# Differential attention in another order: light and heavy query tiles alternate step by step

### Which function is being tuned?

```python
q, k, v = jnp.split(h @ w_in, 3, axis=-1)          # q, k with rotary; two 64-wide maps per head
def block(qp, qb):                                  # one tile of 128 queries
    s = jnp.einsum('bqhcd,bkhcd->bhcqk', qb, k_all).astype(jnp.float32)
    s = jnp.where((qp // CHUNK)[:, None] >= kchunk[None, :], s, NEG_INF)
    p = jax.nn.softmax(s, axis=-1)
    a = (p[:, :, 0] - lam * p[:, :, 1]).astype(v_all.dtype)
    return jnp.einsum('bhqk,bkhd->bqhd', a, v_all)
o = _rmsnorm(o, subln_g) * (1.0 - lam_init)         # per head of 128
out = o.reshape(B, T, DIFF_W) @ w_out
```

### What was edited?

The steps alternate: tile 0 with tile 2 for all heads, then tile 1 with tile 3. Even steps (banks 0, 1) are light, odd steps (banks 2, 3) heavy. GpSimd's order of tiles becomes 4, 0, 2, 1, 3 (`TILE_END`), the counts that engines wait for follow it, and VectorE's multiplies stand at j = 13 (tile 4), 22 (tile 0), 27 (tile 2) and 34, behind the last output (tile 1). The rows of the small sums are shared by tiles 0 and 1, and by 2 and 3. ScalarE's first square head of tile 3 waits until GpSimd is done with tile 1. In the changed file lines from the list of steps on have numbers higher by 6 to 10.

```diff
@@
 
         def pe_turn_y(pe, j):
             t, b = Y_TURN[j]
-            pe.wait_ge(tok_ready, READY["yO"] + (t + 1) % NT + 1)
+            pe.wait_ge(tok_ready, READY["yO"] + TILE_END.index(t) + 1)
             if j == 0:
                 pe.wait_ge(p_done, 2 * NSTEP)
             elif j == 1:
@@
 
 
             if odd:
-                return [(i * NH + h, i, h) for i in range(NP) for h in range(NH)]
+                order = [(2 * e + i, h) for i in (0, 1) for h in range(NH) for e in (0, 1)]
+                return [(n, i, h) for n, (i, h) in enumerate(order)]
             return [(h * NP + i, i, h) for h in range(NH) for i in range(NP)]
 
         NSTEP = NP * NH
+        TILE_END = [NT - 1, 0, 2, 1, 3]
+
+        def o_after(t, heads):
+            return NSTEP + 1 + [(i, h) for _, i, h in steps(1)].index((t, heads - 1))
+
         BEHIND = (3, 2)
 
         def sc_bank(n, odd):
@@
 
                 if odd and j == 13:
                     dve_subnorm(dve, NP)
-                if odd and j > 10 and j % NH == 6:
-                    dve_subnorm(dve, j // NH - 1)
+                if odd and j in (22, 27):
+                    dve_subnorm(dve, (0, 2)[j == 27])
+                if odd and j == NSTEP + d:
+                    dve_subnorm(dve, 1)
 
         def norm_row(t):
-            return t % 2 if t < NP else 2
+            return t // 2 if t < NP else 2
 
         LAST_HEADS = 2
 
@@
 
             heads = NH - LAST_HEADS if t == NP - 1 else NH
             if t < NP:
-                pool.wait_ge(o_done, NSTEP + t * NH + heads)
+                pool.wait_ge(o_done, o_after(t, heads))
             else:
                 pool.wait_ge(sot_done, 2)
             sq = scratch[:, 0:heads * P].rearrange("p (h d) -> p h d", d=P)
@@
         def act_square_head(act, t, h):
 
             row = norm_row(t)
-            act.wait_ge(o_done, NSTEP + t * NH + h + 1)
+            if h == NH - LAST_HEADS:
+                act.wait_ge(srs_done, TILE_END.index(1) + 1)
+            act.wait_ge(o_done, o_after(t, h + 1))
             at0 = h * P
             sq = nc.scalar.activation(scratch[:, at0:at0 + P], tok[:, t, h * P:(h + 1) * P], ACT.Square,
                                       accum_out=s_ss[:, row, h:h + 1])
@@
 
         def pool_subnorm(pool):
             for k in range(NT):
-                row = norm_row((k + NP) % NT)
-                pool_squares(pool, (k + NP) % NT)
+                row = norm_row(TILE_END[k])
+                pool_squares(pool, TILE_END[k])
                 if k == NT - 1:
                     pool.wait_ge(sq_done, 1)
                 nc.gpsimd.tensor_scalar(s_ss[:, row, :], s_ss[:, row, :], 1.0 / P, EPS, ALU.mult, ALU.add).then_inc(gs, 1)
@@
                 nc.gpsimd.tensor_tensor(s_rs[:, row, :], s_ss[:, row, :], nhalf.to_broadcast([P, NH]), ALU.pow).then_inc(srs_done, 1)
 
         def dve_subnorm(dve, t):
-            k = (t + 1) % NT
+            k = TILE_END.index(t)
             dve.wait_ge(srs_done, k + 1)
             heads = tok[:, t, :].rearrange("p (h d) -> p h d", d=P)
             nc.vector.tensor_tensor(heads, heads, s_rs[:, norm_row(t), :].unsqueeze(2).to_broadcast([P, NH, P]),
```

### Where does the old version spend its time?

How to read it: one execution, slowest core, us unless ns; L and a number is a source line. 1 busy time by engine, 2 the same in 40 slices (tenths; PEclk the granted TensorE clock), 3 DMA queues, 4 the chain that set the end, 5 groups by cost and what they waited for, 6 DMA issues and landing times.

```text
span 2512.8 us, 37247 instructions
## 1 busy us (share of the span) xinstructions
PE 2431.2 (97%) x13811; PEld 2153.1 (86%) x13811; DVE 1656.5 (66%) x2730; ACT 1169.1 (47%) x2111; POOL 146.8 (6%) x217
## 2 busy tenths in 40 slices
PE   7999999999999999999999999999999899999998
PEld 5999987887777899988789998877878678999887
DVE  6777647667666877755687775574246868777545
ACT  4454435334345455534544554453223654545444
POOL 1000001100002000000100000010001410000000
PEclk9999999999999999999999999999997999999999
DMA  4333334412303233333533333343344043333345
GB/s 133 99 84 85 104 131 158 124 50 77 111 17 125 78 85 85 85 126 132 161 84 85 85 85 123 129 159 101 114 122 125 10 143 84 85 85 85 109 134 176
DMA packets 260290, 261.89 MB, mean 104 GB/s; under 512 B 25695, under 2 KB 214127, under 8 KB 260128
## 3 DMA queue, kind: packets, MB, share of 16 engines
q1 hardware_dynamic: 255376, 243.83, 32.1%
q0 software_dynamic: 4464, 14.80, 1.7%
q10 hardware_dynamic: 288, 1.10, 0.1%
HBM read 249.11 MB, written 10.58 MB: 103 GB/s over the span
## 4 chain that ended last, share of the span: by engine, by line
PE 82%; DVE 10%; ACT 3%; issue 2%; DMA 2%; POOL 1%; SPq 0%; DVEq 0%; ACTq 0%
PE ps L984 13%; PE ps L986 13%; PE ps L985 13%; PE ps L1042 5%; PE ps L1043 5%; PE ps L1044 5%; PE ps L1455 2%; PE ps L1101 2%; PE ps L1457 2%; PE ps L1456 2%; PE ps L1103 2%; PE ps L1102 2%; PE ps L977 2%; PE ps L2036 1%; PE ps L1973 1%
## 5 line engine op out<-in xcount | busy, mean ns | idle before, releaser
L984 PE MATMUL ps<-xb,w_all 128*128 128x320 f32 x2176 | 673.7, 310 | 8.9 <-ACT scratch L717 6.5
L985 PE MATMUL ps<-xb,w_all 128*128 128x320 f32 x2176 | 673.1, 309 | 0.0
L986 PE MATMUL ps<-xb,w_all 128*128 128x320 f32 x2176 | 673.0, 309 | 0.0
L545 DVE TENSOR_TENSOR w_all<-raw,w_all 128x1024 fp32r<-128x1024 f32 (+1 forms) x204 | 208.2, 1020 | 356.0 <-ACT w_all L555 196.8
L984 PEld LDWEIGHTS ps<-xb,w_all 128*128 128x128 f32 x2176 | 409.0, 188 | 11.8 <-issue 11.8
L986 PEld LDWEIGHTS ps<-xb,w_all 128*128 128x128 f32 x2176 | 409.1, 188 | 0.0
L985 PEld LDWEIGHTS ps<-xb,w_all 128*128 128x128 f32 x2176 | 409.0, 188 | 0.0
L539 ACT ACTIVATE w_all<-raw 128x1024 fp32r<-128x1024 f32 (+1 forms) x204 | 182.6, 895 | 429.6 <-PE ps L1044 237.3
L648 DVE TENSOR_TENSOR w_all<-raw,w_all 128x512 fp32r<-128x512 f32 x364 | 251.5, 691 | 144.4 <-ACT w_all L641 143.6
L641 ACT ACTIVATE w_all<-raw 128x512 fp32r<-128x512 f32 x364 | 229.3, 630 | 182.2 <-PE ps L986 139.2
L1042 PE MATMUL ps<-w_all 128*128 128x512 f32 x528 | 205.9, 390 | 0.9 <-DVE w_all L560 0.9
(11 more groups left out here) (379 smaller groups left out, 4195.8 us busy)
## 6 DMA issues: line engine op xcount, KB each, us to landing
raw<-in_w_ffn_out SPq DMA_DIRECT2D x176, 512.0 KB, 3.3
raw<-in_w_ffn_in SPq DMA_DIRECT2D x120, 512.0 KB, 4.6
gain<-in_w_ffn_in SPq DMA_DIRECT2D x56, 512.0 KB, 4.3
raw<-in_w_in_odd SPq DMA_DIRECT2D x56, 256.0 KB, 2.7
raw<-in_w_out_even SPq DMA_DIRECT2D x16, 512.0 KB, 3.4
raw<-in_w_out_odd SPq DMA_DIRECT2D x16, 512.0 KB, 3.5
gain<-in_norm_g POOLq DMA_DIRECT2D x12, 512.0 KB, 6.6
raw<-in_w_in_even SPq DMA_DIRECT2D x24, 256.0 KB, 2.6
```

Source lines behind the costliest of these rows:

```text
L545: return nc.vector.tensor_tensor(lo, raw[:, RAW[u][0], 0:n], hi.bitcast(F32), ALU.subtract)
L984: nc.tensor.matmul(dst, wl, xh[:, k, :], start=fresh and k == 0, stop=False, skip_group_check=True)
L985: nc.tensor.matmul(dst, wh, xl[:, k, :], start=False, stop=False, skip_group_check=True)
L986: mm = nc.tensor.matmul(dst, wh, xh[:, k, :], start=False, stop=(k == HK - 1), skip_group_check=True)
```

### How fast was the old version?

| | |
|---|---|
| Median of 3 runs | 2512.81 us (2512.09 to 2513.04) |
| Profiled execution, its own time | 2514.61 us |
| Its span | 2512.8 us |
| Busy: TensorE, VectorE, ScalarE, GpSimd | 97%, 66%, 47%, 6% of the span |
| Prompt attention of the odd layer | from about 1923 to 2009 us of the span |

### What happened to the run time?

About level: a run takes 0.35% more time than it did.

The changed kernel took 2522.14 us (median of 9 runs, 2517.51 to 2524.82) against 2512.81 us before (9 runs in the same series): ratio 1.0035, 95% interval 1.0025 to 1.0045, thus **9.3 us slower**. The forecast was +5.8, with a range that ends at 2522.6; the sign and the place are right, the size is 3.5 us short.

A forecast was written before the change was run, and what follows sets the result against it. Tile 0 and most of tile 1 were taken as TensorE-bound at halved clock, tile 2 VectorE-bound, tile 3 both. Attention -2.7, tail +7.5, clock +1.0 gave +5.8: 2518.6 us, range 2514.2 to 2522.6.

The forecast's parts named there:

- Step (4): Behind step 30's output: tile 1's sub-norm waits for GpSimd and delays the projection, +7.5 us, plus +1.0 for TensorE's clock.
- the loop: Alternated steps: a dependency through VectorE and TensorE sets each pair's time, 3.84 us for tiles 0 and 2, 4.77 for 1 and 3.
- rival of a clock that holds: TensorE keeps 2.4 GHz from the first pairs through the stall at step 12: +2.3, 2515.1 us; chance 0.20.
- half clock through tiles 0 and 2: Rival: these pairs don't raise the clock and cost 5.7 instead of 3.84 us each: 2529.8 us; chance 0.07.
- Part (1): Steps 0 to 15, tiles 0 and 2 alternating: at full clock, steps 4 to 12 take 15.3 us, -2.0 us.
- part (3): Steps 16 to 31, tiles 1 and 3 alternating: 40.5 us to step 31's scores against 39.2 before, +1.3 us.
- half clock behind the stall: After the stall at step 12, pairs of tiles 1 and 3 run at half clock and lose about 3.5 us.
- (2): Steps 12 to 16: only one sub-norm stands there, the other moving to step 22, -1.0 us.
- lower row of GpSimd: Tail: of the bounds 7.98 and 8.90 us for GpSimd's work on tile 1, the forecast took 7.98.
- half clock: Tail: after TensorE's wait, transposes of tiles 1 and 2 run at half clock, +1.0 us, between 0 and 2.4.
- the pairing gains nothing: Rival: the attention ends when it did before and the tail's cost stays: +8.5, 2521.3 us; chance 0.13.

The follow-up runs named there:

- short squares: Against the changed kernel, GpSimd's square of tiles 0, 2 and 3 cut into one operation per head, tile 1's left whole: 2519.69 us.
- later squares: Against the changed kernel, GpSimd's squares of tile 3 wait until VectorE has multiplied tile 1: 2520.52 us.
- filler: Against the changed kernel, nine extra matmuls with unused result between TensorE's turns of tile 0 and tile 1: 2521.15 us.
- both together: Against the changed kernel, GpSimd's tile 3 squares start after VectorE's multiply of tile 1, and nine unused matmuls occupy TensorE's wait: 2519.68 us.
- lead of six: Against the kernel alternating tiles 0 and 2 with tile 1's mask rewritten, tile 1's last two heads alternate with tile 3's first two: 2510.21 us.
- first-pair kernel: Against the kernel before, only tiles 0 and 2 alternate, then tile 1, then tile 3, without rewriting tile 1's mask: 2509.08 us, repeated 2509.12.
- first one with the mask: Against the kernel before, tiles 0 and 2 alternate, then tiles 1 and 3 in sequence, tile 1's chunk mask written anew; first measurement: 2510.75 us.
- lead of four heads: Against the changed kernel, tile 1 leads tile 3 by four heads: four light steps, eight alternating, four of tile 3: 2513.94 us.
- second one with the mask: Against the kernel before, tiles 0 and 2 alternate, then tiles 1 and 3 in sequence, tile 1's chunk mask written anew; repeat measurement: 2509.66 us.

### Why was the prediction right, and where it was short?

**Right: the mechanism that decides.** Step (4) said that tile 1's sub-norm would stand alone behind step 30, with GpSimd's 7.98 us as its price. It took 7.90, and the kernel without it was 9.2 us faster, at the time of the kernel before. The queues behind it waited as named. The projection started 8.6 us later than before, counted from step 0, where the forecast named 5 to 6.

**Right: the pairs.** The clock was up from 1922.3, the pairs took 3.84 and, where nothing else came between (20 to 22, 26 to 28), 4.77 and 4.78 us; steps 12 to 16 took 10.50, and the clock fell with the stall. The terms of the loop are there one by one: from the light combine at 1934.90 0.40 us to its transpose, 0.17 to the heavy product, 0.77 to the heavy scores, 0.74 to their last keys and 0.38 to the reduction at 1937.36. The rival of a clock that holds is out, and so is half clock through tiles 0 and 2. Part (1) is 0.5 short of its gain, since the first of its pairs took 4.27 us.

**Failed: part (3), steps 16 to 31, "+1.3".** It measured +3.1, and two errors in it partly offset each other. The first: the sum had VectorE's own work and the loop, and nothing for GpSimd, whose squares of tile 2 begin just when a combine is due. That is 1.5 us on one combine and 0.46 on the next one (1.21 for 0.75, beside a sum by halves); one of 512 columns beside tile 0's square took 1.50 at 1960.61. Half clock from 1977.0 on comes on top. From step 22 to step 26 the changed kernel took 13.79 us, where two pairs of 4.77 and a multiply of 1.2 would be 10.7. The second: half clock behind the stall was put at +3.5, without a sum. Steps 16 to 20 took 10.92 us, 1.4 more than two pairs of 4.77, and 2.4 more than in the profile with short squares, where that half clock had ended. With 1.4 to 2.4 in its place part (3) would have come to between -0.8 and +0.2, and its miss would have been 2.9 to 3.9 us instead of 1.8; that the total came as near as 3.5 us is in part luck. (Seven and a half pairs of 4.77 are also 35.8, not 35.5.)

In medians pairing tiles 1 and 3 costs 3.9 us (2512.94 against 2509.08, in two series), where parts (2) and (3) had it about even. How much of the 3.9 is the collision and how much the clock after it isn't settled: short squares gave back 2.4 us in the median, of which 1.07 lie in the tail by the profile, and the long wait was only moved.

**Mis-sized: part (4).** The path went over the multiply, not over ScalarE's squares and copy: multiply 2.48 us and transposes 3.33 (2011.95 to 2015.28), with the handing over 5.89, where the forecast had 3.48 + 1.0. The multiply was taken at the 1.2 us of the earlier trace rows and thought covered. It costs 1.26 more beside GpSimd, and the kernel that separated the two showed 1.27. The reason given for the lower row of GpSimd ("VectorE is idle beside it now") was seen from one side only: GpSimd was undisturbed, but it then disturbed VectorE.

**Mis-sized: half clock.** Taken at +1.0 with the bound 2.4. It is 1.7 us in the transposes (3.67 against 1.97) and 1.2 in the projection; the filler's path, with both at full clock, was 1.6 us shorter to the projection's start. With the later squares both together gave 2.5 us in the median. The half clock did reach into the projection, to 2017.9; no run has transposes alone, so what they count for the clock stays open.

**The rival "the pairing gains nothing"** (2521.3 us) came nearest in time, but as a mechanism it holds for tiles 1 and 3 only: tiles 0 and 2 gained 3.6 and 4.4 us in two measurements.

### What carries over to other kernels?

Before tiles are interleaved to balance engines, look at which tile now ends last but one and what serial work hangs on its end; an order that keeps the longest tile alone at the end hides that work, and half of the interleaving may be worth more than all of it. When an engine that was off the path gets new neighbours, compare the start of its long operations with the short ones on the critical engine: cut every long one (cutting the squares alone moved the wait to the sum behind them), or start them behind the short one. Judge such a change by medians and by kernels that differ in one part, since one profile can move by 3 us with the place of a half-clock stretch.

### What did the runs show of the hardware?

**VectorE waits for a GpSimd operation in progress when both its inputs lie in SBUF.** The combine took 1.98 us instead of 0.48, the multiply 2.48 instead of 1.22, and the multiply ended 1.08 us after GpSimd's square. From 1955 us on, in six of the profiles (before, changed, tiles 0 and 2 alone, no squares of tile 1, short squares, lead of six), 26 combines and multiplies took longer than usual: each by what was left of GpSimd's square or sum at their start, less 0.14 to 0.21 us. The profile shows the wait as a longer operation and not as idle time. Where no more than 0.21 us was left, nothing was added. GpSimd's power operation on 128x8 is an exception: a combine that began 0.09 us into its 1.65 us took its usual time (timeline of the changed kernel):

```profile
1976.01 1.65 POOL L2224 TENSOR_TENSOR small<-small 128x8 f32<-128x8 f32 x1
...
1976.10 0.48 DVE L2134 SCALAR_TENSOR_TENSOR att<-att,small 128x256 f32<-128x256 f32 x1
```

With inputs from PSUM it didn't wait: `xT_lo`, from PSUM and SBUF, took its usual 1.28 us at 2010.53 beside the square of 2010.11 to 2011.58 in the kernel with the later squares. It works the other way too. In the first-pair kernel VectorE's multiply ran from 1997.93 to 1999.14, and GpSimd's square of 768 columns (1.47 us elsewhere) took longer:

```profile
1998.10 2.38 POOL L2192 TENSOR_TENSOR scratch<-tok 128x768 f32<-128x768 f32 x1 [6.54 <-DVE tok L2140]
```

The Trainium skill says so (SBUF — State Buffer, Who interferes with whom): a VectorE instruction with two SBUF inputs contends with a GpSimd instruction that reads SBUF, and whoever issues first has the shared ports for its whole instruction. The traces agree, in both directions, except for the power operation, which reads SBUF and held up no combine.

**After a long wait of this kind the clock fell in most profiles.** Seven profiles have a combine of 1.8 us or more. In six of them (the changed kernel, filler, later squares, both, no squares of tile 1, first one with the mask) a half-clock stretch began 2 to 8.3 us after the combine's start. In the seventh, with short squares, the clock stayed at 1.00 from the combine of 1.83 us at 1980.20 on until the tail. The six with no combine so long (before, tiles 0 and 2 alone twice, tiles 1 and 3 alone, lead of four heads, second one with the mask) had no half clock from 1962.2 us on up to the scores of step 31. In the kernel with a lead of six, VectorE's multiply took 2.03 us at 1987.41, and half clock came from 1992.1 on. That is an association with one exception; that the wait is the cause is not shown.

**A busier TensorE had the lower clock.** TensorE was busy for 26.71 of 27.30 us at 0.50 with tile 0 and then tile 2 in sequence, and for 21.96 of 27.30 us at 1.00 with tiles 0 and 2 in pairs. The Trainium skill (TensorE: Matmul & The Clock Gate, Why this matters for your kernels) asks for continuous work to get the full clock; these two rows disagree.
